# Unused expert blocks passed without signals, the gather of expert rows in two stages, and the adaLN sums made by VectorE alone

## The edit

- A block that isn't used now skips its code with no signals. Signals inside a conditional count on semaphores of their own, one set per layer, so nothing behind needs them; at the end of the experts TensorE, ScalarE, VectorE and GpSimd each drain and signal once, and what follows waits for those four.
- In a block, ScalarE splits `down_e` of block j ahead of the store of block j-1, not after it.
- Of the two rows of each token, the lower one in `y_rows` is gathered (four gathers) when all blocks but the last are stored, the higher one (four gathers) after the last. VectorE works out the order and its weights.
- adaLN pieces are cut 512 columns wide (2 KB runs): at the start 512 inputs by 512 columns, later 256 by 512. VectorE multiplies a row block by its `cond` scalar and adds it to the sum in one instruction of 512 elements per partition; GpSimd has no part in it. Four later pieces make four columns, with four matmuls together.

```diff
-ADA_BY_PE, ADA_BY_POOL = (0, 3, 7), (1, 4, 6)
+ADA_BY_PE = (0, 3, 6)
...
+    def scoped(self, name):
+
+        if not self.scope:
+            return name
+        for banks, pair in ((("sc0_", "sc1_"), "sc01_"), (("pj0_", "pj1_"), "pj01_"), (("pj2_", "pj3_"), "pj23_")):
+            if name.startswith(banks):
+                name = pair + name[4:]
+        return name + self.scope
+
...
-def if_used(cnt, engine, used, j, compute=True):
+def if_used(cnt, engine, used, l, j, otherwise=None):
 
 
...
@@ -139,19 +150,13 @@
     if j < N_EXP:
         yield
         return
-    first = len(cnt.signals)
+    outer, cnt.scope = cnt.scope, f"_over{l}"
     with engine.If(used > j - N_EXP):
         yield
-    totals = {}
-    for sem, by in cnt.signals[first:]:
-        totals[sem.num] = sem, by + totals.get(sem.num, (sem, 0))[1]
-    signals = list(totals.values())
-    with engine.Else():
-        if compute:
-            engine.drain().then_inc(*signals[0])
-            signals = signals[1:]
-        for sem, by in signals:
-            engine.sem_inc(sem, by)
+    if otherwise:
+        with engine.Else():
+            otherwise()
+    cnt.scope = outer
 
 
...
+                        for k in range(4):
+                            at = part_of[q] + j
+                            mm = nc.tensor.matmul(dst[:, at:at + 1], w[:, k, j * P:(j + 1) * P],
+                                                  cond[:, q % 2 * 4 + k:q % 2 * 4 + k + 1], start=k == 0, stop=k == 3)
...
-                for q in ADA_SUMMED:
-                    pe.wait_ge(*af("ada_first_summed", q))
-                    for j in range(2):
-                        mm = nc.tensor.matmul(dst[:, 2 * q + j:2 * q + j + 1], ada_sums[:, q, j * P:(j + 1) * P], ones[:, 0:1],
+                for g in range(4):
+                    summed = [q for q in ADA_SUMMED if q // 2 == g]
+                    pe.wait_ge(*af("ada_first_summed", summed[-1]))
...
             def ada_later(l, n):
 
+                if n % 4 < 3:
+                    return
                 q = q_of["ada_half", l, n]
                 pe.wait_ge(*af("ada_summed", q))
                 dst = open_bank("tr", ("mod", l, n))
-                nc.tensor.matmul(dst[:, 0:1], ada_part[:], ones[:, 0:1], start=True, stop=True).then_inc(
-                    *ev("tr_full", ("mod", l, n)))
+                for j in range(4):
+                    mm = nc.tensor.matmul(dst[:, j:j + 1], ada_part[:, j * P:(j + 1) * P], ones[:, 0:1], start=True, stop=True)
+                mm.then_inc(*ev("tr_full", ("mod", l, n)))
 
...
                         if j < BLOCKS:
-                            hidden(j, 0)
+                            with if_used(cnt, pe, used, l, j):
+                                hidden(j, 0)
...
                         if j + 1 < BLOCKS:
-                            turn_rows(l, j + 1, used)
+                            with if_used(cnt, pe, used, l, j + 1):
+                                turn_rows(l, j + 1)
...
                 from_block(0)
+                pe.drain().then_inc(*ev("experts_left_by_pe", l))
+                pe.wait_ge(*af("experts_left_by_act", l))
+                pe.wait_ge(*af("experts_left_by_dve", l))
+                last.clear()
 
...
-                    with if_used(cnt, act, used, block_of(p)):
-                        nc.scalar.activation(whi(p), raws(p), ACT.Copy).then_inc(*ev("w_high", p))
+                    with if_used(cnt, act, used, pieces[p][1], block_of(p)):
+                        act.wait_ge(*af(f"raw{slot_of[p]}_loaded", p))
+                        if leaves(split_before[p], p):
+                            act.wait_ge(*af("experts_left_by_pe", pieces[split_before[p]][1]))
+                        elif split_before[p] is not None:
+                            act.wait_ge(*af(*pe_done(split_before[p])))
+                        if pieces[p][0] == "gate_e" and pieces[p][2] == 0:
+                            act.wait_ge(*af("pj3_full", ("su", pieces[p][1], 3)))
+                        nc.scalar.activation(whi(p), raws(p), ACT.Copy).then_inc(*ev(high_name(p), p))
...
+                                act.wait_ge(*af(f"pj{j % 2}_full", ("su_e", l, j)))
                                 nc.scalar.activation(swish[:, 1024 + j % 2 * 256:1280 + j % 2 * 256], bank[f"pj{j % 2}"][:, 0:256],
                                                      ACT.Silu).then_inc(*ev("swish_e", (l, j)))
                         if j + 1 < BLOCKS:
                             high_until(q_of["up_e", l, j + 1])
+                        if j < BLOCKS:
+                            high_until(q_of["down_e", l, j])
...
+            def weigh(acc, w, k0, fresh, name):
+
+                for k in range(w.shape[1]):
+                    c = cond[:, k0 + k:k0 + k + 1]
+                    if fresh and k == 0:
+                        ins = nc.vector.tensor_scalar(acc, w[:, k, :], c, None, ALU.mult)
+                    else:
+                        ins = nc.vector.scalar_tensor_tensor(out=acc, in0=w[:, k, :], scalar=c, in1=acc, op0=ALU.mult, op1=ALU.add)
+                    sig = ev(*name) if k == w.shape[1] - 1 else ev("dve_step", (*name, k))
+                    ins.then_inc(*sig)
+                    dve.wait_ge(*(af(*name) if k == w.shape[1] - 1 else af("dve_step", (*name, k))))
...
             def ada_first():
                 n = ADA_FIRST
                 dve.wait_ge(*af("small_loaded", 0))
                 dve.wait_ge(*af("pj0_full", ("mod", 0)))
-                nc.vector.tensor_tensor(mod[:, 0, 0:n], bank["pj0"][:, 0:n], cols[:, 0, COL_BADA:COL_BADA + n], ALU.add).then_inc(
-                    *ev("pj0_free", ("mod", 0)))
+                step(nc.vector.tensor_tensor(mod[:, 0, 0:n], bank["pj0"][:, 0:n], cols[:, 0, COL_BADA:COL_BADA + n], ALU.add),
+                     "mod_sums")
+                for i, q in enumerate(ADA_BY_PE):
+                    g = 4 * (q // 2)
+                    ins = nc.vector.tensor_tensor(mod[:, 0, g:g + 4], mod[:, 0, g:g + 4],
+                                                  bank["pj0"][:, part_of[q]:part_of[q] + 4], ALU.add)
+                ins.then_inc(*ev("pj0_free", ("mod", 0)))
                 dve.wait_ge(*af("pj0_free", ("mod", 0)))
                 factors(0, 0)
 
...
-                dve.wait_ge(*af("ada_weighed", q))
-                nc.vector.tensor_reduce(ada_part[:], rawp(q).rearrange("p (k n) -> p n k", k=KC), AX.X, ALU.add).then_inc(
-                    *ev("ada_summed", q))
+                dve.wait_ge(*af(f"raw{slot_of[q]}_loaded", q))
+                weigh(ada_part[:], rawp(q).rearrange("p (k n) -> p k n", k=2), n % 4 * 2, n % 4 == 0, ("ada_summed", q))
...
+            def order(l):
+
+                row = [few[:, 5 + i, :] for i in range(2)]
+                low, high, first_low, first_high, a, b = (few[:, i, :] for i in (0, 1, 2, 3, 4, 7))
+                nc.vector.tensor_tensor(low, row[0], row[1], ALU.min)
+                nc.vector.tensor_tensor(high, row[0], row[1], ALU.max)
+                nc.vector.tensor_tensor(first_low, row[0], row[1], ALU.is_lt)
+                step(nc.vector.tensor_tensor(first_high, row[0], row[1], ALU.is_ge), ("order", l, 0))
+                nc.vector.tensor_copy(rows_o[:, 0, :], low)
+                nc.vector.tensor_copy(rows_o[:, 1, :], high).then_inc(*ev("rows_ordered", l))
+                for i, m in enumerate(((first_low, first_high), (first_high, first_low))):
+                    nc.vector.tensor_tensor(a, w_tok[:, 0, :], m[0], ALU.mult)
+                    step(nc.vector.tensor_tensor(b, w_tok[:, 1, :], m[1], ALU.mult), ("order", l, 1 + 2 * i))
+                    step(nc.vector.tensor_tensor(w_ord[:, i, :], a, b, ALU.add), ("order", l, 2 + 2 * i))
...
                 for t in range(NT):
                     xs = x[:, t, :]
-                    dve.wait_ge(*af(f"gathered0_{t}", l))
-                    step(nc.vector.scalar_tensor_tensor(out=xs, in0=gate[:, t, :], scalar=w_tok[:, 0, t:t + 1], in1=xs,
-                                                        op0=ALU.mult, op1=ALU.add), ("mix", l, t))
+                    dve.wait_ge(*af("gathered0", l))
+                    nc.vector.scalar_tensor_tensor(out=xs, in0=early[t], scalar=w_ord[:, 0, t:t + 1], in1=xs,
+                                                   op0=ALU.mult, op1=ALU.add).then_inc(*ev("dve_step", ("mixed", l, t)))
+                for t in range(NT):
+                    xs = x[:, t, :]
+                    dve.wait_ge(*af("dve_step", ("mixed", l, t)))
                     dve.wait_ge(*af(f"gathered1_{t}", l))
-                    nc.vector.scalar_tensor_tensor(out=xs, in0=merged[:, t, :], scalar=w_tok[:, 1, t:t + 1], in1=xs,
+                    nc.vector.scalar_tensor_tensor(out=xs, in0=gate[:, t, :], scalar=w_ord[:, 1, t:t + 1], in1=xs,
                                                    op0=ALU.mult, op1=ALU.add).then_inc(*ev("x_ready", (l + 1, 0, t)))
```

(132 more changed lines are left out.)

196 lines of the change are left out of this document (89 added, 107 removed).

## The program it belongs to

```python
cond = jax.nn.silu(c)
for l in range(DEPTH):
    mod = (cond @ w_ada[l] + b_ada[l])[:, None, :]          # w_ada[l]: 1024 x 6144
    sh_m, sc_m, g_m, sh_f, sc_f, g_f = jnp.split(mod, 6, axis=-1)
    h = rms_norm(x, norm_mix_g[l]) * (1.0 + sc_m) + sh_m
    x = x + g_m * token_mixers(h, ...)
    h = rms_norm(x, norm_ffn_g[l]) * (1.0 + sc_f) + sh_f
    x = x + g_f * moe_ffn(h, ...)
...
out = swiglu(h, sh_gate, sh_up, sh_down)                    # moe_ffn
for e in range(N_EXPERTS):                                  # combine: 2 experts of 16 per token
    out = out + combine[..., e:e + 1] * swiglu(h, w_gate[e], w_up[e], w_down[e])
```

## Where the time went without the edit

| | |
|---|---|
| time, median of 3 (range) | 1848.75 us (1845.89 to 1850.34) |
| the profiled execution | 1848.02 us, span 1846.2 us |
| PE busy | 1617.7 us (88%) |
| DVE / ACT / POOL busy | 1081.1 / 741.0 / 790.2 us |
| granted TensorE clock, mean | 0.939 |
| L1849, POOL multiply of a later adaLN piece | 80 times, mean 1915 ns |
| L1310, DVE reduce of a later adaLN piece | 80 times, mean 1980 ns |
| L1926, the eight gathers of layer 1 | first issued at 1823.05 us |

### Profiler output for the unedited kernel

The page is one execution under the profiler, slowest core; times in us unless marked ns, Lnnn a source line. Parts: engine busy times, 40 slices in busy tenths (PEclk is TensorE's granted clock), DMA queues, the critical chain, the costliest instruction groups (busy, mean ns, idle before and its releaser), DMA issues.

```text
span 1846.2 us, 23028 instructions
## 1 busy us (share of the span) xinstructions
PE 1617.7 (88%) x8880; PEld 1360.8 (74%) x8880; DVE 1081.1 (59%) x1794; ACT 741.0 (40%) x1035; POOL 790.2 (43%) x291
## 2 busy tenths in 40 slices
PE   5799987899999989999659999879989988999992
PEld 5687775668777768888548877666877776888881
DVE  5426548555666664777451444766465565487774
ACT  1333244533323242767333323552333224356660
POOL 2334444255464534444234434315436353435442
PEclk9999998899999998999869999889999999999996
DMA  8245354245644237899442232222332312779994
GB/s 286 69 137 168 97 151 146 83 133 159 188 148 149 69 108 269 309 382 382 166 164 92 87 111 80 91 72 81 114 126 80 107 66 91 283 271 381 383 366 164
DMA packets 249210, 314.23 MB, mean 170 GB/s; under 512 B 8448, under 2 KB 196480, under 8 KB 249088
## 3 DMA queue, kind: packets, MB, share of 16 engines
q1 hardware_dynamic: 231568, 255.38, 42.0%
q10 hardware_dynamic: 12368, 38.35, 5.4%
q0 software_dynamic: 5152, 18.88, 2.8%
HBM read 268.54 MB, written 44.04 MB: 169 GB/s over the span
## 4 chain that ended last, share of the span: by engine, by line
PE 54%; DVE 22%; DMA 6%; POOL 6%; ACT 6%; issue 5%; ACTq 1%; SPq 1%; DVEq 0%; POOLq 0%
PE pj L454 13%; PE pj L455 13%; PE pj L456 13%; PE ov L625 4%; DVE hT_lo L1690 4%; ACT hT_hi L926 3%; POOL w_lo L1855 3%; PE tr L617 2%; DMA raw<-in_w_in 2%; POOL merged L1883 2%; DVE val L1761 2%; DVE aux L1502 2%; DVE hT_lo L1714 1%; PE sc L609 1%; DVE w_lo L1690 1%
## 5 line engine op out<-in xcount | busy, mean ns | idle before, releaser
L454 PE MATMUL pj<-w_hi,hT_hi 128*128 128x256 f32 (+3 forms) x1744 | 618.7, 355 | 20.8 <-POOL w_lo L1855 14.6
L1855 POOL TENSOR_TENSOR w_lo<-raw,w_hi 128x2048 fp32r<-128x2048 f32 (+2 forms) x85 | 391.5, 4606 | 552.3 <-ACT w_hi L926 552.2
L455 PE MATMUL pj<-w_lo,hT_hi 128*128 128x256 f32 (+3 forms) x1744 | 597.2, 342 | 0.0
L456 PE MATMUL pj<-w_hi,hT_lo 128*128 128x256 f32 (+3 forms) x1744 | 596.8, 342 | 0.0
L454 PEld LDWEIGHTS pj<-w_hi,hT_hi 128*128 128x128 f32 x1744 | 337.8, 194 | 78.1 <-POOL w_lo L1855 20.6
L456 PEld LDWEIGHTS pj<-w_hi,hT_lo 128*128 128x128 f32 x1744 | 336.0, 193 | 37.3
L455 PEld LDWEIGHTS pj<-w_lo,hT_hi 128*128 128x128 f32 x1744 | 337.0, 193 | 32.3 <-issue 0.5
L926 ACT ACTIVATE w_hi<-raw 128x2048 fp32r<-128x2048 f32 (+2 forms) x94 | 178.3, 1897 | 199.2 <-PE pj L456 139.0
L1849 POOL TENSOR_TENSOR raw<-raw,cond 128x1024 f32<-128x1024 f32 x80 | 152.7, 1915 | 149.3 <-DMA raw<-in_w_ada 149.3
L1310 DVE TENSOR_REDUCE ada_part<-raw 128x128 f32<-128x1024 f32 x80 | 158.4, 1980 | 1.7 <-POOL raw L1849 1.7
L1069 ACT ACTIVATE logit<-logit,mneg 128x128 f32<-128x128 f32 (+1 forms) x96 | 54.0, 563 | 213.6 <-DVE mneg L1494 213.6
(11 more groups left out here) (321 smaller groups left out, 2611.8 us busy)
## 6 DMA issues: line engine op xcount, KB each, us to landing
raw<-in_w_in SPq DMA_DIRECT2D x48, 1024.0 KB, 6.3
raw<-in_w_ada SPq DMA_DIRECT2D x80, 512.0 KB, 4.0
y_rows<-val ACTq DMA_DIRECT2D x34, 512.0 KB, 6.8
x_rows<-mask SPq DMA_DIRECT2D x23, 512.0 KB, 8.0
raw<-in_e_up SPq DMA_DIRECT2D x11, 1024.0 KB, 13.8
gate<-in_e_up SPq DMA_DIRECT2D x11, 1024.0 KB, 13.3
gate<-in_e_gate SPq DMA_DIRECT2D x10, 1024.0 KB, 12.4
merged<-in_e_down SPq DMA_DIRECT2D x10, 1024.0 KB, 11.3
```

The costliest lines, as they stand in the source:

```text
L454: nc.tensor.matmul(dst, sta[0], mov[0], start=first, stop=False)
L455: nc.tensor.matmul(dst, sta[0], mov[1], start=False, stop=False)
L456: return nc.tensor.matmul(dst, sta[1], mov[0], start=False, stop=final)
L1855: nc.gpsimd.tensor_tensor(wlo(p), raws(p), whi(p).bitcast(F32), ALU.subtract).then_inc(*ev("w_low_by_pool", p))
```

## On the chip

New time over old: 0.9961, so close to no change.

The changed kernel takes 1840.32 us (median of 9, 1833.28 to 1847.27); the kernel before, measured beside it, 1848.95 us (median of 9). The ratio is 0.9961 with a 95% interval of 0.9943 to 0.9980: faster by 0.4%, some 7 us, where 46 us were forecast. The profiled execution took 1840.32 us.

The account below looks back on a forecast made before the run. The prediction saw three stretches with separate limits: adaLN sums at the start, waits and gathers ending each layer's experts, and late VectorE in attention. Gains 9 + 22 + 15 = 46 us gave 1802 us, between 1784 and 1822 us.

Parts of the forecast that it names:

- Attention, forecast +15 us: Attention of both layers: TensorE waits 32.5 and 18.6 us where VectorE ran late; 15 us of the 51 us expected back.
- the new sums at 1.4 us a piece against 1.98: Later adaLN pieces in attention: VectorE falls from 1.98 to about 1.4 us each, 80 times, some 45 us less work.
- The prediction's own way to a slower kernel: Short dependent VectorE instructions and nested conditionals cost more; attention loses 40 us, total about 1860 us; chance of slower 0.03.
- 4.48 us as what a multiply of a piece costs VectorE: Start: a piece VectorE multiplies and reduces costs 4.48 us, then about 3.7 us; four new instructions estimated at 2.7 us.
- The share that TensorE gets of VectorE's time: Attention: of some 45 us of VectorE work removed, TensorE, doing the same products, gets only 15 us back.
- The start, forecast 9 us: Start: TensorE waits for VectorE's adaLN sums, which should end near 42 us instead of 51.03 us; gain 9 us.
- The last block of a layer, forecast 3.9 us each: End of each layer's experts: waits of 1.92 us for ScalarE's split and 1.94 us for VectorE's Else branch go.
- The gathers, forecast 7 us a layer: End of each layer's experts: four of eight gathers go early, saving about 5 us of issue and about 2 us of transfer.

## Review

### Why the prediction was wrong

The kernel got 0.4% faster (1848.95 to 1840.32 us, ratio 0.9961; the spans of the two traces differ by 7.7 us), where 46 us were forecast. Direction right, size wrong; the failing step is the one on attention, and three smaller terms were too large.

**Attention, forecast +15 us, came out at -10.5 us (-18.1 in layer 0, +7.6 in layer 1). This is the main cause.** The forecast took the new sums at 1.4 us a piece against 1.98, so some 45 us of VectorE's time saved in 80 pieces, of which TensorE would get a third. Unhindered, a piece of two adding instructions takes 2 x 0.752 = 1.50 us, so that price was nearly right. What was missed is that a VectorE instruction that adds one SBUF tensor to another is held for as long as GpSimd runs its 4.6 us weight split, and that the old pair (GpSimd multiplies, VectorE reduces) was not: of 80 reduces none took over 2.04 us, though in layer 0 41 of 48 ran beside GpSimd; the longest new adding instruction took 5.03 us. In all the later sums took 145.7 us of VectorE, not 158.4: 13 us saved in place of 45, and of these 0.8 us in layer 0 (95.4 to 94.6 us), where the loss was. At three ends of a branch in layer 0 a sum was held for 5.0 us, TensorE then had no work for 3.5 us, and its granted clock was 0.5 (1.2 GHz) for the 13.7, 13.7 and 17.1 us behind; before, for 6.8, 6.8 and 3.4.

With one wait added, so that GpSimd begins its split behind the last sum, and no work changed, layer 0's attention fell from 622.9 to 604.1 us and the kernel to 1826.13 us, 0.9914 of the time before (0.9884 to 0.9944), where the change alone had 0.9961. With the later sums put back to the old pair, layer 0's attention was 604.2 us. With the adding instructions cut to 8 of 512 columns the hold was the same 4.6 us. The prediction's own way to a slower kernel had attention losing time too, but by short instructions that each wait for the one before; the added wait left those as they were and took the loss away, so that was not the cause.

The Trainium skill states the rule (SBUF — State Buffer, "Who interferes with whom"): a VectorE instruction with two SBUF inputs contends with a GpSimd instruction that reads SBUF, the pair of ports is an exclusive lock, and whoever comes second is blocked for the whole instruction, while one SBUF input outside the 2-port modes does not contend. The traces agree: the reduces aren't held, and neither are the additions with one operand in PSUM (the gates, 685 ns mean in both kernels, at most 689 ns though 44 of 48 ran beside GpSimd).

A sign stood in the trace of the kernel before. The prediction took 4.48 us as what a multiply of a piece costs VectorE. That multiply, the third line here (4.55 us in the timeline), was itself held and ended 2.1 us after GpSimd's; the same multiply 14 us earlier, with GpSimd idle, took 2.29 us:

```profile
19.67 2.29 DVE L1287 TENSOR_TENSOR aux<-aux,cond 128x2048 f32<-128x2048 f32 x1 [0.23 <-DMA aux<-in_w_ada]
...
32.76 3.60 POOL L1872 TENSOR_TENSOR qT<-qT,cond 128x2048 f32<-128x2048 f32 x1 [2.42 <-DMA qT<-in_w_ada]
...
33.95 4.55 DVE L1287 TENSOR_TENSOR proj<-proj,cond 128x2048 f32<-128x2048 f32 x1
```

The prediction never asked what GpSimd does while the new instructions run.

**The share that TensorE gets of VectorE's time was forecast at a third (15 of 45 us); it was about a quarter, and uneven.** With the wait added the later sums took 126.9 us, 31.5 us less than before, and attention was 8.0 us shorter than before: 0.7 us in layer 0 and 7.3 us in layer 1. With the additions cut to 8 columns, against the changed kernel and with the holds at the three ends still there, 81.6 us less gave 22.7 us: 17.6 in layer 0 and 5.1 in layer 1. Two traces of one attention code differ by 2 to 3 us a layer, so these shares are rough. So of the 25.5 us between forecast and result on attention, 18.5 us came back with the one wait (-10.5 to +8.0); the other 7 us are work that was not saved (31.5 us, not 45) and the smaller share. Part of why layer 0 gained so little with the wait is in the trace: the wait moved a GpSimd split onto a VectorE scan, which took 4.82 us in place of 0.95, and a gap of 4.2 us of TensorE and 13.7 us of half clock followed. How much more layer 0 would give without that is open: no run separates it.

**The start, forecast 9 us, gave 6.5.** VectorE's sums ended at 39.92 us, earlier than the 42 forecast. Then what bound was the last piece given to TensorE (landed 31.4 us, 6.99 us of matmuls) and 16 turns in a row behind it, 6.84 us, most of which used to run beside VectorE's reduces. The prediction followed VectorE alone.

**The last block of a layer, forecast 3.9 us each, gave 0.4 and 0.6.** The 1.94 us that the chain puts down to the Else branch were the time of VectorE's own split of the last weight (2.29 us, from 1810.93 us), which is still needed: 2.30 us in the chain after. And ScalarE's split of 1.92 us did not leave the chain: it has to wait until TensorE has left the buffer that it fills, and in layer 1 it only begins 0.1 us behind that where it was 1.7 us. TensorE's gap ahead of the last product shrank from 5.2 to 4.6 us in layer 0 and from 5.8 to 4.5 us in layer 1.

**The gathers, forecast 7 us a layer, gave 5.3 and 3.5.** Issue shrank from 11.07 to 4.81 us, as forecast (5 us). But the early gathers, 2 MB in all, are not over when the last block's store is issued (in layer 1 it is issued at 1814.96 us and they land until 1819.5): the store landed in 5.1 and 5.9 us, where it took 2.9 and 3.1. With all eight gathers behind the store it landed in 2.9 us, and the two ends were 9.8 us longer. So the early gathers are worth their price, and the ends gained 8.8 us, not 14.

The sum by the traces: 6.5 - 10.5 + 8.8 + 1.0 for the last blocks + 1.8 in the router and shared-expert stages = 7.6 us.

### What to carry to other kernels

Before work is moved from GpSimd to VectorE, or fused into an instruction that reads two SBUF tensors, look at what GpSimd does at the same time: compare the shortest and the longest instruction of one shape, for a held one is shown as busy and its mean hides it. Here one wait that puts GpSimd's 4.6 us behind a 1.5 us sum was worth about as much again as the whole change had brought (ratio to the kernel before 0.9914, against 0.9961). An added wait moves the other engine's instruction, so look where it lands then: here one fell on a scan. Price a gap of TensorE with the clock behind it, and follow every engine that feeds a point: when the slowest gets faster, ask which one ends last then.

### What the runs showed of the hardware

- A VectorE instruction of 8 columns (median 227 ns) took 4.6 us beside a GpSimd split of 4.59 us: the hold lasts for what is left of GpSimd's instruction, whatever VectorE's own length. An addition of 512 columns that began 1.8 us into a split took 3.33 us.
- The single-input multiply by a scalar, SBUF to SBUF, is held too: 477 ns median, up to 3.64 us in the changed kernel. The Trainium skill (SBUF — State Buffer, "Who interferes with whom") has `tensor_scalar` among the forms that can enter a 2-port mode and so contend, and the trace agrees.
- In the expert stage VectorE's split of the down weights rose from 2.63 to 4.50 us, as it now begins while GpSimd is at its own, and VectorE was busy 94 us of 100 in place of 78; the stage took 172.2 us against 172.6, so holds off the path cost nothing there.
- A gap of 3.5 us in TensorE was followed by 13.7 to 17.1 us of half clock. The three gaps are 10.7 us of the 18.8 us that the added wait gave back in layer 0; the half clock fell by 23.9 us with them. The gap is not all of it: with the gaps gone the clock was still halved for 3.4, 10.2 and 10.2 us at these places, and in the kernel before a gap of 5.0 us at 286 us was followed by 6.8 us only.
